# State-space scan: one single-pass product per head spreads the decays' rows, and ScalarE makes the second head's capped differences

### Which function is being tuned?

```python
a_cum = jnp.cumsum(dt * a.reshape(SSM_GROUPS, SSM_HPG), axis=2)
xdt = x * dt[..., None]
seg = a_cum[:, :, :, None] - a_cum[:, :, None, :]
causal = jnp.tril(jnp.ones((CHUNK, CHUNK), bool))[None, None, :, :, None, None]
decay = jnp.exp(jnp.where(causal, seg, -jnp.inf))
cb = jnp.einsum('bcign,bcjgn->bcijg', cm, bm)
y_diag = jnp.einsum('bcijg,bcijgr,bcjgrp->bcigrp', cb, decay, xdt)
```

### What does the change do?

A pair's two heads used to get a bank of their own together, alternating between two banks by `t`. Now the first head of every pair goes to one bank and the second to the other, and `t` alternates between the halves of each bank. `a_cum_rows` is held as a high and a low part in 64 rows, both of the type that TensorE takes in a single pass, and the one-hot column picks both parts at once. VectorE makes the first head's capped differences as before; ScalarE makes the second head's, negated, by Relu with scale -1, and undoes the sign in its exponential, which is now one instruction for each head. `spread(t)` waits for both engines' differences of `t - 1`; before, it waited for VectorE's of `t - 2`. Three semaphores of an earlier stage's small loads became one, which also makes room for the new one; those hunks are left out here.

```diff
@@ -258,7 +258,7 @@
         ring = sb_both("ring", [P, RING, KB, NB])
         w_high_plain = sb_both("w_high", [P, 2, KB, NB])
         ada_w = sb("ada_w", [P, 2, KB, NB])
-        ada_more = sb("ada_more", [P, 2, KB, NB])
+        ada_more = sb_both("ada_more", [P, 2, KB, NB])
         mods = sb("mods", [P, ADA_GROUPS * PIECES * 2])
         gains = sb("gains", [P, 4, DT])
         xT = sb("xT", [P, DT, T])
...
@@ -590,6 +589,7 @@
         dt_s, at = carve(we_flat, at, TT, SSM_HEADS)
         dt_p, at = carve(we_flat, at, TT, SSM_HEADS)
         dta, at = carve(we_flat, at, TT, SSM_HEADS)
+        hot, at = carve(we_flat, at, SSM_HEADS)
         a_cum, at = carve(we_flat, at, TT, SSM_HEADS)
         assert at <= 2048
         cb, at = carve(ada_sum_flat, 0, SSM_GROUPS, SEG)
...
@@ -1173,8 +1173,18 @@
             log_and_exp()
 
             def decays(t):
+                act.wait_ge(seg_psum, t + 1)
+                if t >= 2:
+                    act.wait_ge(y_psum, t - 1)
+                rows = MISC[1][:, T * (t % 2):T * (t % 2) + T]
+                for i, (dst, src) in enumerate(((slice(0, T), slice(0, T)), (slice(T, SEG), slice(P, T)))):
+                    ins = nc.scalar.activation(seg[:, t % 2, 1, dst], rows[:, src], ACT.Relu,
+                                               bias=a_cum[:, i, 2 * t + 1:2 * t + 2], scale=-1.0)
+                ins.then_inc(seg_clamped, 1)
                 act.wait_ge(seg_ready, t + 1)
-                nc.scalar.activation(seg[:, t % 2], seg[:, t % 2], ACT.Exp).then_inc(seg_exp, 1)
+                nc.scalar.activation(seg[:, t % 2, 0], seg[:, t % 2, 0], ACT.Exp)
+                act.wait_ge(seg_clamped, t + 1)
+                nc.scalar.activation(seg[:, t % 2, 1], seg[:, t % 2, 1], ACT.Exp, scale=-1.0).then_inc(seg_exp, 1)
 
             def group_squared(g):
 
...
@@ -1849,12 +1859,13 @@
 
             def spread(t):
 
-                if t >= 2:
-                    pe.wait_ge(seg_ready, t - 1)
+                if t >= 1:
+                    pe.wait_ge(seg_ready, t)
+                    pe.wait_ge(seg_clamped, t)
                 for h in range(2):
-                    one_hot = ident[0:SSM_HEADS, 2 * t + h:2 * t + h + 1].to_broadcast([SSM_HEADS, P])
-                    last = nc.tensor.matmul(MISC[t % 2][:, T * h:T * h + T], one_hot, a_cum_rows[0:SSM_HEADS, :],
-                                            start=True, stop=True)
+                    both_rows = rounded(hot[0:2 * SSM_HEADS, 2 * t + h:2 * t + h + 1]).to_broadcast([2 * SSM_HEADS, P])
+                    last = nc.tensor.matmul(MISC[h][:, T * (t % 2):T * (t % 2) + T], both_rows,
+                                            rounded(a_cum_rows[0:2 * SSM_HEADS, :]), start=True, stop=True)
                 last.then_inc(seg_psum, 1)
 
             def contract(t):
...
@@ -2695,11 +2706,10 @@
                 dve.wait_ge(seg_psum, t + 1)
                 if t >= 2:
                     dve.wait_ge(y_psum, t - 1)
-                for h in range(2):
-                    rows = MISC[t % 2][:, T * h:T * h + T]
-                    for i, (dst, src) in enumerate(((slice(0, T), slice(0, T)), (slice(T, SEG), slice(P, T)))):
-                        ins = nc.vector.tensor_scalar(seg[:, t % 2, h, dst], rows[:, src],
-                                                      a_cum[:, i, 2 * t + h:2 * t + h + 1], 0.0, ALU.subtract, ALU.min)
+                rows = MISC[0][:, T * (t % 2):T * (t % 2) + T]
+                for i, (dst, src) in enumerate(((slice(0, T), slice(0, T)), (slice(T, SEG), slice(P, T)))):
+                    ins = nc.vector.tensor_scalar(seg[:, t % 2, 0, dst], rows[:, src],
+                                                  a_cum[:, i, 2 * t:2 * t + 1], 0.0, ALU.subtract, ALU.min)
                 ins.then_inc(seg_ready, 1)
 
             lower_to(first_block["xbc"] + 2)
...
@@ -2719,7 +2729,13 @@
                 if m == 2:
                     dve.wait_ge(a_cum_psum, 1)
                     nc.vector.tensor_copy(a_cum, MISC[1][:, 0:TT * SSM_HEADS].rearrange("p (t h) -> p t h", t=TT))
-                    nc.vector.tensor_copy(a_cum_rows[0:SSM_HEADS, :], MISC[2][0:SSM_HEADS, 0:T]).then_inc(a_cum_ready, 1)
+                    rows, high = MISC[2][0:SSM_HEADS, 0:T], rounded(a_cum_rows[0:SSM_HEADS, :])
+                    for lo in (0, SSM_HEADS):
+                        own = slice(lo, lo + SSM_HEADS)
+                        nc.vector.tensor_copy(rounded(hot[own, :]), ident[own, own])
+                    link(nc.vector.tensor_copy(high, rows))
+                    nc.vector.tensor_tensor(rounded(a_cum_rows[SSM_HEADS:2 * SSM_HEADS, :]), rows, high, ALU.subtract)\
+                        .then_inc(a_cum_ready, 1)
                     dve.wait_ge(a_cum_ready, 1)
                 if m in (6, 7):
                     for g in (2 * (m - 6), 2 * (m - 6) + 1):
```

More of the change, by code:

```diff
@@ L391, in program @@
         hid_ready = sem("hid_ready")
-        lam_here = sem("lam_here")
+        s5_small_here = sem("s5_small_here")
         braw_here = sem("braw_here")
-        dq_here = sem("dq_here")
-        c_here = sem("c_here")
         c_copied = sem("c_copied")
@@ L455, in program @@
         seg_ready = sem("seg_ready")
+        seg_clamped = sem("seg_clamped")
         seg_exp = sem("seg_exp")
@@ L757, in _ @@
                 if n == PIECES + 4:
-                    pool.dma_start(s5_small[:, 20:23], dram["s5_lam"]).then_inc(lam_here, 16)
-                    pool.dma_start(s5_c[:, :, :, :], dram["s5_c"]).then_inc(c_here, 16)
-                    pool.dma_start(s5_dq[:, :], dram["s5_dq"]).then_inc(dq_here, 16)
+                    pool.dma_start(s5_small[:, 20:23], dram["s5_lam"]).then_inc(s5_small_here, 16)
+                    pool.dma_start(s5_c[:, :, :, :], dram["s5_c"]).then_inc(s5_small_here, 16)
+                    pool.dma_start(s5_dq[:, :], dram["s5_dq"]).then_inc(s5_small_here, 16)
             pool.wait_ge(blocks_done, first_block["glu"])
@@ L928, in _ @@
             log_and_exp()
-            act.wait_ge(lam_here, 16)
+            act.wait_ge(s5_small_here, 48)
             nc.scalar.activation(s5_dt, s5_logdt, ACT.Exp).then_inc(s5_fun, 1)
@@ L1017, in _ @@
                 if n == 2:
-                    act.wait_ge(c_here, 16)
+                    act.wait_ge(s5_small_here, 48)
                     nc.scalar.activation(s5_c[:, 1], s5_c[:, 1], ACT.Copy, scale=-1.0).then_inc(c_copied, 1)
@@ L2286, in s5_steps @@
             def s5_steps():
-                dve.wait_ge(lam_here, 16)
+                dve.wait_ge(s5_small_here, 48)
                 link(nc.vector.tensor_scalar(s5_lr, s5_lr_raw, -1e-4, None, ALU.min))
@@ L2350, in s5_kernels @@
                 if m == 0:
-                    dve.wait_ge(dq_here, 16)
+                    dve.wait_ge(s5_small_here, 48)
                 elif m % 2 == 0:
```

### Where does the old version spend its time?

The page is one execution under the profiler, slowest core; times in us unless marked ns, Lnnn a source line. Parts: engine busy times, 40 slices in busy tenths (PEclk is TensorE's granted clock), DMA queues, the critical chain, the costliest instruction groups (busy, mean ns, idle before and its releaser), DMA issues.

```text
span 1199.0 us, 21888 instructions
## 1 busy us (share of the span) xinstructions
PE 1135.0 (95%) x9382; PEld 1012.6 (84%) x9382; DVE 815.9 (68%) x1377; ACT 555.8 (46%) x869; POOL 44.7 (4%) x71
## 2 busy tenths in 40 slices
PE   4999899999999998879999999999999999988798
PEld 2787778998888885479999999999888999977698
DVE  0487857877597865765666645588888856577755
ACT  1413334454110136454555533456667645467844
POOL 0110000000000000000000000000000000041000
PEclk9899999999999998999999999989989999998999
DMA  9998766898668854965455555434423344433242
GB/s 375 398 360 290 261 246 253 310 338 328 217 233 261 297 203 174 297 245 185 140 194 182 176 179 188 142 125 166 152 71 106 121 169 168 141 134 114 71 141 71
DMA packets 37490, 246.45 MB, mean 206 GB/s; under 512 B 4369, under 2 KB 5553, under 8 KB 8593
## 3 DMA queue, kind: packets, MB, share of 16 engines
q1 hardware_dynamic: 28272, 182.36, 44.1%
q0 software_dynamic: 6240, 43.94, 9.7%
q10 hardware_dynamic: 2880, 18.74, 3.8%
HBM read 225.24 MB, written 19.79 MB: 204 GB/s over the span
## 4 chain that ended last, share of the span: by engine, by line
PE 77%; DVE 9%; DMA 8%; ACT 4%; issue 1%; SPq 1%; ACTq 0%; DVEq 0%
PE ps L1386 16%; PE ps L1388 16%; PE ps L1390 16%; PE ps L1393 9%; PE ps L1489 2%; DMA ca_dram<-more 2%; DVE big L2205 2%; PE ps L1856 2%; DMA ring<-ca_dram 1%; DMA more<-in_ada_w 1%; DVE ring_rounded L2107 1%; PE ps L1462 1%; PE ps L1961 1%; PE ps L1535 1%; DMA ring<-in_blocks 1%
## 5 line engine op out<-in xcount | busy, mean ns | idle before, releaser
L1386 PE MATMUL ps<-sq_rounded,w_high_rounded 128*128 128x256 f32 x1200 | 346.8, 289 | 1.7 <-DVE mixT_rounded L2114 1.3
L1390 PE MATMUL ps<-sq_rounded,ring_rounded 128*128 128x256 f32 x1200 | 341.5, 285 | 0.0
L2107 DVE TENSOR_TENSOR ring_rounded<-ring,w_high_rounded 128x1024 fp32r<-128x1024 f32 x220 | 260.9, 1228 | 102.6 <-ACT w_high_rounded L803 95.4
L1388 PE MATMUL ps<-hT_rounded,w_high_rounded 128*128 128x256 f32 x992 | 282.9, 285 | 0.0
L803 ACT ACTIVATE w_high_rounded<-ring 128x1024 fp32r<-128x1024 f32 x220 | 219.9, 1049 | 86.9 <-PE ps L1390 71.1
L1386 PEld LDWEIGHTS ps<-sq_rounded,w_high_rounded 128*128 128x128 f32 x1200 | 232.5, 194 | 13.2 <-issue 9.8
L1390 PEld LDWEIGHTS ps<-sq_rounded,ring_rounded 128*128 128x128 f32 x1200 | 232.4, 194 | 0.0
L1388 PEld LDWEIGHTS ps<-hT_rounded,w_high_rounded 128*128 128x128 f32 x992 | 192.7, 194 | 0.1
L1386 PE MATMUL ps<-more_rounded,w_high_rounded 128*128 128x256 f32 x448 | 127.4, 284 | 0.0
L1390 PE MATMUL ps<-more_rounded,ring_rounded 128*128 128x256 f32 x448 | 126.8, 283 | 0.0
L1393 PE MATMUL ps<-big,ring 128*128 128x256 f32 x512 | 113.3, 380 | 0.0
(11 more groups left out here) (415 smaller groups left out, 1669.0 us busy)
## 6 DMA issues: line engine op xcount, KB each, us to landing
ring<-in_blocks SPq DMA_DIRECT2D x141, 1024.0 KB, 4.9
ada_w<-in_ada_w POOLq DMA_DIRECT2D x27, 1024.0 KB, 8.3
ada_more<-in_ada_w POOLq DMA_DIRECT2D x13, 1024.0 KB, 7.8
we_dram<-we_t ACTq DMA_DIRECT2D x8, 1024.0 KB, 6.8
ca_dram<-more ACTq DMA_DIRECT2D x8, 1024.0 KB, 10.8
ring<-we_dram SPq DMA_DIRECT2D x8, 1024.0 KB, 5.3
ring<-ca_dram SPq DMA_DIRECT2D x8, 1024.0 KB, 13.4
big<-in_ada_w SPq DMA_DIRECT2D x4, 1024.0 KB, 11.4
```

Of the source, the lines that this page charges most:

```text
L1386: nc.tensor.matmul(out, high[:, k, columns], x_high, start=start, stop=False, skip_group_check=True)
L1388: nc.tensor.matmul(out, high[:, k, columns], x_low, start=False, stop=False, skip_group_check=True)
L1390: last = nc.tensor.matmul(out, low[:, k, columns], x_high, start=False, stop=stop, skip_group_check=True)
L2107: nc.vector.tensor_tensor(rounded(w), w, w_high[:, c % 2, ks], ALU.subtract)\
```

### How long did it take before?

| what | value |
|---|---|
| time, median of 3 runs | 1200.35 us (1198.48 to 1203.65) |
| span of the profiled execution | 1199.0 us |
| granted TensorE clock, mean share of full speed | 0.975 |
| TensorE products busy | 1135.0 us (95%) |
| VectorE busy | 815.9 us (68%) |
| ScalarE busy | 555.8 us (46%) |
| products of `spread` (line 1856), first and last start | 854.9 and 935.3 us |

### What did the forecast say?

TensorE was taken to bound the z stage of the scan; +5 - 3 - 1.7 + 1 gave about +1.3 us, with 0.8 for a lower clock, so no change: 1202.5 us, range 1195 to 1209.

### Did it help?

The edit hardly moved the run time (+0.47%).

| what | before | with the change |
|---|---|---|
| time, median | 1200.04 us (13 runs, 1195.63 to 1203.65) | 1205.84 us (13 runs, 1202.4 to 1210.03) |
| ratio to before, 95% interval | | 1.0047 (1.003 to 1.0064) |
| span of the profiled execution | 1199.0 us | 1207.4 us |
| granted TensorE clock, mean | 0.975 | 0.974 |
| TensorE / VectorE / ScalarE busy | 1135.0 / 815.9 / 555.8 us | 1127.5 / 806.8 / 567.3 us |

The change makes the kernel slower by about half a per cent, 5.8 us. The work did shrink on TensorE and on VectorE, and ScalarE took some over; the end came later all the same. Now and then an execution runs at a lower granted clock from start to end, as one of the single-pass spread alone did (1259.02 us at 0.838, against 1189 to 1196 us otherwise), and no time or ratio here counts it.

What follows compares the result with a forecast made beforehand.

Steps and rivals of the forecast that it cites:

- the gain would be eaten by the waits: z stage: fourteen cheaper spreads give back about 10.5 us in all, and the new waits take nearly all of it.
- 0.8 more for a lower clock: z stage: 0.8 us added to the sum of +1.3 us, for a lower clock after the early idle time.
- The price of the spread: Each pair's spread in the z stage: two single-pass products take about 0.3 us instead of 1.05, giving back about 0.75 us.
- The start of the stage: Second spread waits for ScalarE after its table load; first z unit starts at about 861.9 instead of 856.9, 5 us lost.
- took 3 back in the next unit: Second pair of spreads, cheaper and in a stretch at low clock, returns about 3 of the 5 us lost.
- The later units: Each later z unit: second spread waits for ScalarE's SiLU and table load, ending at 3.7 us, where the old order ended.
- the two units with statistics: Only the two z units with group statistics in front gain, about 0.85 us each, 1.7 us in the sum.
- ScalarE's added work: z stage: ScalarE, fuller by some 16 us of work in 82, adds about 1 us of lateness.

### Why was the prediction right, and its sum too small?

**The main cause.** The change slows the kernel because each spread must now wait until the spread just before it has been read by both engines: TensorE stood 13.9 us in front of spreads in the profiled execution, against nothing before. With the single-pass product and ScalarE's differences kept, and only the banks alternating by pair of heads again, so that the wait reaches back two pairs, the kernel took 1192.12 us against 1201.54 us for the kernel before on the same runs (ratio 0.9925), and no spread waited. With the change as it is the ratio is 1.0047. So the layout of the banks, with the wait that it asks for, costs about 1.2%, more than the cheaper product brings. The sizes fit: the stage of the scan took 13.3 us less with the banks by pair (76.60 us instead of 89.92). With VectorE alone making the differences, the same pair of kernels gives the same answer: ratio 1.0096 with a bank for each head and the close wait, 0.9933 with the banks by pair.

**That the gain would be eaten by the waits.** The forecast was 1202.5 us, no change, with 1195 to 1209; measured were 1205.84 us and 1.0047, inside the half per cent, but only just. The mechanism was right, the sum was too small: +1.3 us and 0.8 more for a lower clock, 2.1 together, against 3.3 in the stage and 5.8 in the medians.

**The price of the spread.** The prediction put two single-pass products at 0.3 us, a gain of 0.75 us for each pair. The chain of waits has them at 0.43 us (910.95 to 911.38) against 1.05 us before, so 0.62 us. A small miss, in the direction of slower. The single-pass spread alone, with the old waits and VectorE's work as it was, took 1192.89 us (ratio 0.9933), so this gain is real where nothing stands in its way.

**The start of the stage.** The prediction lost 5 us before the first z unit, to the wait of the second pair's spread, and took 3 back in the next unit, from two cheaper spreads in a stretch at low clock. The wait was named rightly, ScalarE's table load included, and so was its size: from the first spread to the first z product it took 7.3 us instead of 2.0, so 5.3 more. What was short was the clock. Behind the wait the first z unit's products came every 0.21 us instead of every 0.12 us for about 3.5 us, as the chain of waits of the change shows:

```profile
868.03 0.51 PE ps L1396
868.54 0.21 PE ps L1398
868.76 0.21 PE ps L1400
```

The granted clock from the first spread to the first contraction was 0.81 where it had been 1.00. That cost 1.6 us, for which the forecast had 0.8. Up to the first contraction the change so lost 6.9 us (10.84 to 17.79 us).

The next stretch, to the contraction of pair 2, took back 3.9 us (14.31 to 10.46). That this is near the 3 us forecast is luck, for the cause was another. These are lines of the same stretch before the change:

```profile
866.67 2.00 PE ps L1856 x4
868.68 1.06 PE ps L1869 x4
870.16 2.00 PE ps L1856 x4
873.10 0.21 PE ps L1386
```

With the change no spread of this stretch ran at the low clock: the granted clock was 1.00 in it, against 0.64 before. By an estimate from these steps and those at full clock (1.05 us for a spread, 0.81 for a contraction, 0.12 for a z product), the low clock had cost this stretch about 4.5 us before. The cheaper spreads give 1.2 us at full clock, and a new wait of TensorE takes 2.0 us away; with the clock left out, this stretch would have lost a little instead of gaining.

With the second pair's spread moved behind the first z unit, and all else as changed, the kernel took 1198.21 us, and the first contraction came after 10.21 us. The start is therefore the largest single part of the loss, worth 7.8 us by the two ratios (0.9982 and 1.0047). In the stage it is 6.6 of the 13.3 us by which the change is longer than with the banks by pair; the shorter waits behind it are the rest.

**The later units.** The prediction let ScalarE end the wait in every ordinary unit and found no gain there, a gain of 1.7 us in the two units with statistics, and a loss of 1 us to ScalarE's lateness. The six units together took 61.67 us against 61.51, so 0.16 us lost where 0.7 were forecast as gained. Near in size, but the causes were only half right. Of the two units with statistics one gained: from its contraction to the next z unit it took 2.6 us instead of 3.7. Behind the other, TensorE still waited 1.0 us for ScalarE, which had SiLU, the table load and two instructions of the statistics in front (0.47 and 0.42 us). And VectorE ended two of the waits there (1.7 and 1.5 us), and one of 2.0 us in the stretch ahead of them. At that one, the longest, and again at the last one it was making the low part of the next weights when the spread came due, as the timeline of the change shows:

```profile
879.06 2.36 DVE L2118 TENSOR_TENSOR ring_rounded<-ring,w_high_rounded 128x1024 fp32r<-128x1024 f32 x2
879.23 0.29 PEld L1867 LDWEIGHTS ps<-ada_more_rounded,we_t_rounded 64*128 64x128 f32 x2 [0.17 <-issue]
879.24 0.50 PE L1867 MATMUL ps<-ada_more_rounded,we_t_rounded 64*128 64x256 f32 x2
...
881.33 0.48 DVE L2781 SCALAR_TENSOR_TENSOR big<-big,we_t,ps 128x256 f32<-128x256 f32 x1
881.73 0.74 DVE L2711 TENSOR_SCALAR ada_more<-ps,we_t 128x256 f32<-128x256 f32 x2
...
882.52 0.50 PE L1867 MATMUL ps<-ada_more_rounded,we_t_rounded 64*128 64x256 f32 x2 [1.98 <-DVE ada_more L2711]
```

The rows to be read were there at 879.74, VectorE turned to them at 881.73, and TensorE stood for 1.98 us. VectorE works in the order of its program, so a wait on its next short instruction is a wait on whatever stands ahead. The Trainium skill, in "TensorE: Matmul & The Clock Gate", the table at the top, calls its queue strict first in, first out; the trace agrees, with the 2.36 us above.

**ScalarE's added work.** The prediction charged it 1 us. With banks by pair, the kernel in which ScalarE makes half the differences (0.9925) and the one in which VectorE makes all of them (0.9933) are alike, so by itself this half of the change costs nothing that can be measured and brings nothing either. Under the close wait it seems to help: with VectorE alone making the differences there, the kernel took 1211.47 us, ratio 1.0096 (1.0061 to 1.0131) against 1.0047 (1.003 to 1.0064). But TensorE's waits in front of spreads summed to 13.3 us there, no more than the 13.9 of the change; the granted clock over the stage was lower, 0.87 against 0.94, and why the low stretches were longer there is not shown.

**What was not tried, and what stays open.** The close wait was never just dropped while both halves of one bank alternate. The Trainium skill, in "PSUM — Partial Sum Buffer", the section on bank collisions, says that two engines must not be in one bank, within the same group of 32 partitions, at a time, whichever columns they use; no run here shows that, since none let it happen. About 2.5 us of the 5.8 us lie outside the z stage or in the scatter of the runs. The profiled execution of the change entered that stage 5.8 us late. Of this, 3.7 us were there at the end of the state-space stage, which passes its weights through memory, and 1.6 us come from a stretch some 80 us ahead of the z stage, whose products ran at the lower clock for longer (21.39 us from 780.29 us on at a granted clock of 0.76, against 19.75 us from 776.60 us on at 0.83 before). The kernels with the banks by pair, with VectorE alone and with the later second spread share all of the change that lies ahead of the z stage, and their traces are late at its start too, by 6.5, 5.2 and 2.4 us, with the same 1.6 us each. Only one execution of the kernel before has a trace, so whether these delays belong to the change or to the executions is not shown. The merged semaphore of the small loads was never tried alone.

### What carries over to other kernels?

When a change moves what shares a bank, count again how far back each wait reaches: one bank for each reader let two engines read side by side, but it turned a slack of two pairs into a slack of one, and every late reader then held TensorE. Before splitting work over two engines, ask which of them is late at that point for other reasons (a table load, a large instruction ahead in its queue), because the producer will wait for the later one. The half of a change that shortens the busy engine is best timed alone: here it was worth 0.7%, and the rest of the change, as built, cost more than that.

### What did the runs show of the hardware?

A wait of TensorE can cost more than its length. Behind the change's seventh z unit a 1.5 us wait, from 941.2 to 942.7 us, was followed by z products at the lower of the clock's two levels, 1.2 GHz instead of 2.4 GHz. The chain of waits shows the step, start, length and line:

```profile
943.67 0.21 PE ps L1398
943.88 0.21 PE ps L1400
...
946.92 0.12 PE ps L1400
```

The same wait in the kernel with the later second spread (1.5 us, to 932.76 us) was followed by a low stretch too. Not every wait was: those of 2.0 and 1.7 us that ended at 882.52 and 892.74 us in the change left the granted clock at 1.00.

In the six later units the granted clock was 0.97 with the change and 0.95 with the close wait on VectorE alone, and 1.00 both before the change and with the banks by pair. Not every lower stretch was new: the kernel before had one too, behind its only long wait (0.64 from 865.72 to 880.03 us). The change moved that one forward, onto the first z unit, and back at full clock (1.00) from 878.43 us on it ran its next unit faster than before. Over the whole stage the granted clock was 0.94 both before and with the change.
